# Constant matmuls on TensorE ahead of the token transposes of three layer norms

### What is the reference?

```python
for l in range(DEPTH):                                    # DEPTH = 2
    h = hybrid_mixer(x, l, w_in[l], ...)                  # z = x @ w_in[l], ..., merged @ w_out[l]
    x = layer_norm(DN_ALPHA * x + h, ln1_g[l], ln1_b[l])
    xf = x.reshape(B * S, D)
    idx, wts = route(xf, router_w[l], router_bias[l])     # 8 of 64 experts for each token
    y = (routed_experts(xf, idx, wts, expert_w_gate_up[l], expert_w_down[l])
         + shared_expert(xf, shared_w_gate_up[l], shared_w_down[l]))
    x = layer_norm(DN_ALPHA * x + y.reshape(B, S, D), ln2_g[l], ln2_b[l])
```

### What does the change do?

A helper multiplies a constant (`ident`, the 128x128 identity in float32) by 512 columns of the constants `cst`, also float32, into the bank that the next transposes will overwrite; nothing reads the products. It is called for even j, that is once for each token tile, after the bank has been acquired and before TensorE waits for `ln_done`: 5 and 4 times for tiles 0 and 1 ahead of layer 1's input projection, and 4 and 0 times behind each first norm. These are 17 matmuls in one execution.

```diff
+            def keep_warm(b, n):
+
+                for _ in range(n):
+                    mm(b[:], ident, cst[:, P:P + 512], start=True, stop=True)
+
             start = shorts = 0
             for l in range(L):
                 for task in PLAN:
...
                         else:
 
+                            if j % 2 == 0:
+                                keep_warm(b, ((5, 4), (4, 0))[i][t])
                             pe.wait_ge(ln_done, TT * (2 * l - 1 + i) + t + 1)
                         for c in range(4):
                             ins = nc.tensor.transpose(b[:, P * c:P * c + P], x_tok[:, t, 4 * (j % 2) + c::KD], ident)
```

### Where does the old version spend its time?

How to read it: one execution, slowest core, us unless ns; L and a number is a source line. 1 busy time by engine, 2 the same in 40 slices (tenths; PEclk the granted TensorE clock), 3 DMA queues, 4 the chain that set the end, 5 groups by cost and what they waited for, 6 DMA issues and landing times.

```text
span 1626.2 us, 21647 instructions
## 1 busy us (share of the span) xinstructions
PE 1540.6 (95%) x8770; PEld 960.6 (59%) x8770; DVE 517.1 (32%) x946; ACT 413.4 (25%) x653; POOL 332.8 (20%) x94
## 2 busy tenths in 40 slices
PE   4999899899999999999979989989999999999996
PEld 4989896744544544444478979946444444444442
DVE  2246563412222222222232575443222222222224
ACT  2446340211211211211236354311121121121121
POOL 3858581000000000000157575700000000000000
PEclk7999999899999999999989999989999999999998
DMA  8433347599999999879744243595999999996992
GB/s 255 173 129 131 126 176 319 221 398 426 424 411 412 418 409 410 358 315 410 317 146 156 104 156 123 189 372 214 423 427 412 419 417 406 415 415 249 416 416 83
DMA packets 79741, 495.86 MB, mean 305 GB/s; under 512 B 6080, under 2 KB 11456, under 8 KB 46656
## 3 DMA queue, kind: packets, MB, share of 16 engines
q1 hardware_dynamic: 72320, 487.31, 74.1%
q10 hardware_dynamic: 7360, 7.67, 1.5%
HBM read 493.92 MB, written 1.05 MB: 304 GB/s over the span
## 4 chain that ended last, share of the span: by engine, by line
PE 90%; DVE 6%; ACT 1%; ACTq 1%; DMA 0%; issue 0%; POOL 0%; SPq 0%; DVEq 0%
PE bank L1328 28%; PE bank L1171 17%; PE bank L1354 14%; PE bank L1283 8%; PE bank L1300 8%; PE bank L1241 4%; PE bank L1140 3%; PE bank L1258 2%; PE bank L1340 1%; PE bank L1315 1%; DVE arena L803 1%; PE bank L1249 1%; PE bank L1291 1%; ACT w_hi L573 1%; PE bank L1183 1%; DVE arena L804 1%
## 5 line engine op out<-in xcount | busy, mean ns | idle before, releaser
L504 POOL TENSOR_TENSOR w_lo<-ring_w,w_hi 128x2048 fp32r<-128x2048 f32 x64 | 298.7, 4674 | 709.1 <-ACT w_hi L573 696.2
L1171 PE MATMUL bank<-x_hi,w_hi 128*128 128x256 f32 x704 | 206.3, 293 | 21.7 <-DVE x_lo L929 12.2
L1171 PE MATMUL bank<-x_lo,w_hi 128*128 128x256 f32 x704 | 203.0, 288 | 0.0
L1171 PE MATMUL bank<-x_hi,w_lo 128*128 128x256 f32 x704 | 202.7, 288 | 0.0
L1328 PE MATMUL bank<-gu_a,arena 128*64 128x512 f32 x768 | 170.1, 595 | 0.0
L1328 PE MATMUL bank<-arena 128*64 128x512 f32 x768 | 170.1, 595 | 0.0
L1091 DVE TENSOR_TENSOR y_lo<-bank,y_hi 128x512 fp32r<-128x512 f32 x128 | 88.6, 692 | 227.5 <-ACT y_hi L698 227.5
L1079 DVE SCALAR_TENSOR_TENSOR hid<-hid,gate_s,bank 128x256 f32<-128x256 f32 x64 | 30.7, 480 | 404.9 <-ACT hid L689 404.9
L1171 PEld LDWEIGHTS bank<-x_hi,w_hi 128*128 128x128 f32 x704 | 139.0, 197 | 26.3 <-issue 22.8
L1171 PEld LDWEIGHTS bank<-x_lo,w_hi 128*128 128x128 f32 x704 | 139.0, 197 | 0.2
L1171 PEld LDWEIGHTS bank<-x_hi,w_lo 128*128 128x128 f32 x704 | 138.9, 197 | 0.0
(11 more groups left out here) (179 smaller groups left out, 2088.6 us busy)
## 6 DMA issues: line engine op xcount, KB each, us to landing
gu_a<-in_expert_w_gate_up SPq DMA_DIRECT2D x24, 4096.0 KB, 14.1
arena<-in_expert_w_gate_up SPq DMA_DIRECT2D x24, 4096.0 KB, 14.7
ring_w<-in_expert_w_gate_up SPq DMA_DIRECT2D x32, 2048.0 KB, 10.8
ring_w<-in_w_in SPq DMA_DIRECT2D x25, 2048.0 KB, 8.2
dn_a<-in_expert_w_down SPq DMA_DIRECT2D x24, 2048.0 KB, 12.3
arena<-in_expert_w_down SPq DMA_DIRECT2D x24, 2048.0 KB, 11.7
dn_c<-in_expert_w_down SPq DMA_DIRECT2D x16, 2048.0 KB, 11.9
ring_w<-in_w_out SPq DMA_DIRECT2D x4, 2048.0 KB, 8.4
```

The costliest lines, as they stand in the source:

```text
L504: pool.tensor_tensor(chunk_part(w_lo, n), chunk_in(n), chunk_part(w_hi, n).bitcast(F32), ALU.subtract).then_inc(w_lo_ready, 1)
L1171: ins = mm(b[:, S * c:S * c + S], lhs, rhs, start=(k == 0 and a + w == 0), stop=(k == KD - 1 and a == 1))
```

### What were the times without the change?

| | |
|---|---|
| median of 3 runs | 1628.69 us (1628.48 to 1630.86) |
| the profiled execution: its own time, its span | 1627.95 us, 1626.2 us |
| TensorE (PE) busy | 1540.6 us, 95% of the span |
| VectorE (DVE) busy | 517.1 us, 32% |
| ScalarE (ACT) busy | 413.4 us, 25% |
| GpSimd (POOL) busy | 332.8 us, 20% |
| mean granted TensorE clock | 0.973 of full |
| TensorE's share of the chain of waits that ended last | 90% |

### Did it help?

About level: a run takes 0.31% less time than it did.

| | before | after |
|---|---|---|
| median | 1628.29 us (8 runs, 1626.41 to 1630.86) | 1624.05 us (8 runs, 1622.09 to 1624.68) |
| ratio to before | | 0.9969, 95% interval 0.9960 to 0.9978 |
| profiled execution: its span | 1626.2 us | 1622.5 us |
| TensorE busy | 1540.6 us | 1549.6 us |
| mean granted clock | 0.973 | 0.984 |

The kernel became 4.2 us faster. The forecast was 9 us.

A forecast was written before the change was run, and what follows sets the result against it. It took TensorE's path as the bound, with half-clock stretches behind three norms; 3 us from layer 0, 4 from layer 1 and 2.5 from the second norm made 9 us less: 1619.5 us, 1615 to 1626 in 8 of 10 cases.

The forecast's parts named there:

- its two largest terms, those of the first norms: Behind the first norms, router and shared expert: about 3 us gained in layer 0 and 4 us in layer 1.
- That idle waits at the norms cost TensorE its clock, and constants keep it up: At three norms: TensorE waits 3.7 us or more, then its clock falls to half and stays there after work is back.
- The most that could come back: In the three half-clock stretches TensorE is busy about 9.6, 7.9 and 10 us; full clock returns at most 13.7 us.
- That four and five constant matmuls fit the waits: Ahead of the norms' transposes: one matmul costs 0.86 us, four take 3.5 us and five 4.3 us.
- That the constants delay the first tile's transposes, and the router by 1.2 us: In a first norm: tile 0's transposes move about 3 us later, ScalarE's gather copy goes first, router starts 1.2 us later.
- That the router and the shared expert then run at full clock, 3 us for layer 0 and 4 us for layer 1: Behind the first norms: router takes 3.5 us instead of 7.1; expert selection ends together with the shared expert's first half.
- the strongest on the other side: Between transposes and router: clock falls anyway in short gaps, only delays stay, about 1632 us; slower overall had chance 0.05.
- That the second norm gives 2.5 us: Ahead of layer 1's input projection: 2.5 us gained, where the projection's first 3.7 us run at half clock.
- That the expert loop passes the gain on: In the expert loop behind the norms: it is bound by TensorE, so the gain reaches the kernel's end.

### Why the prediction held in direction and missed in size

The measured 1624.05 us is within the range that was given, 1615 to 1626 us, and the forecast of 1619.5 us was 4.6 us too low: 4.2 us were gained of 9. The main cause of the small gain is at the two first norms: the constants delayed the router, the wait ahead of it grew to 1.53 us, and behind it the clock fell once more for 6.8 us. With that wait filled as well the kernel took 1618.0 us. The range held because it was wide; its two largest terms, those of the first norms, did not come true.

- **That idle waits at the norms cost TensorE its clock, and constants keep it up.** Right. Before, the clock fell to 0.50 during the wait for normalised tokens at the second norm and at layer 1's first norm, and in layer 0 during the 0.88 us wait ahead of the router just behind it; it came back 10 to 14 us later. With the waits filled it was at 1.00 through all of them. The most that could come back was put too low: TensorE was busy for 9.8, 7.8 and 11.1 us of these stretches, not 9.6, 7.9 and 10, so half of it is 14.4 us and not 13.7. Nor is it busy without a break ahead of the second norm, where it waits 1.41 us just before its last combines.
- **That four and five constant matmuls fit the waits.** Right. One matmul was put at 0.86 us and took 0.89 us; the waits for normalised tokens fell from 3.7 to 0.2 us and from 8.2 to 1.2 us.
- **That the constants delay the first tile's transposes, and the router by 1.2 us.** Right as a mechanism, too large in size. The wait ahead of the router grew from 0.88 to 1.53 us, now ended by ScalarE's copy. The router came 0.65 us later in layer 0 and 0.2 us earlier in layer 1, where before the second tile's transposes had run at half clock too. At full clock the delay costs 0.7 us for each first norm: 18.1 us from the out projection to the shared expert's second half with the constants ahead of the first tile and the router's wait filled, 17.4 us with them behind the first tile. With the transposes turned late and no constants the kernel took 1633.8 us instead of 1628.3, but there the half-clock stretches grew too.
- **That the router and the shared expert then run at full clock, 3 us for layer 0 and 4 us for layer 1.** This is the step that failed. The delay was priced as time on the path, and not as idle time in which the clock is lost again. With the change the clock fell 4 us after that wait began, in both layers, for 6.8 us, and router and shared expert's first half took 14.0 us instead of 15.1 to 15.4, not the 10.7 us of full clock. The two first norms gave 0.7 and 1.2 us in the profile. (The router alone, put at 3.5 us, takes 3.7 to 3.8 us at full clock.) Two more constants ahead of the router, which leave its start where it was, gave full clock and 1618.0 us. The first norms' constants put behind the first tile's transposes, where the wait really is, gave 1616.6 us. In all four first norms of these two profiles the clock held. This way of failing had been named as the strongest on the other side, at 1632 us; it came about, but later and for a shorter time than that figure assumed.
- **That the second norm gives 2.5 us.** The profile of the change has 2.4 us there, but the constants at the second norm alone moved the time by 0.6 us (ratio 0.9996, interval 0.9987 to 1.0005). So this term failed too. With the wait ahead of the projection filled as well it was 0.9 us (0.9983 to 1.0001). In both profiles with constants at the second norm alone the projection ran at full clock and the clock fell once more some 55 us later, for 3.4 us, where the kernel before had kept it. That the constants cause this fall is not shown: the same part of layer 0's mixer lost its clock in three of eight profiles, with the same code ahead of it in all. From the last combine to the end of layer 1's out projection three profiles without these constants took 270.6 to 271.0 us and five with them 268.2 to 270.0 us; the change's 2.4 us come from the shortest of the five.
- **That the expert loop passes the gain on.** Right, as far as these profiles show. Between layer 0's shared expert (308.10 and 308.06 us) and the last combine (813.88 and 813.84 us) the two profiles stay level, and layer 1's lead of 3.6 us behind its first norm is 3.7 us at the end.

Constants at the first norms alone gave 1623.3 us. So the change's gain is nearly all that of the first norms (4.9 us by the medians, 3.9 by the ratio), and less than half of the 11.7 us that 17 constants gave once they opened no longer wait ahead of the router.

The half clock is 0.50 and nothing between in every window that lies wholly in such a stretch. The Trainium skill, "TensorE: Matmul & The Clock Gate", section "What's actually happening", says so too: only two levels occur.

What stays open is why the same wait sometimes costs the clock and sometimes doesn't. Behind the unfilled wait of 1.52 us it fell in three of four first norms, and in one execution in layer 0 but not in layer 1; behind the 1.75 us ahead of the projection it fell in two of four profiles; behind 0.98 us in layer 0's mixer in three of eight. Behind the 0.88 us ahead of the router, with the wait before it filled, it held in both layers of one profile. The same section of the Trainium skill says that the window in which TensorE's activity is monitored runs freely and does not start with the kernel, so that the point at which the clock changes in a kernel's opening ramp differs from run to run. The traces agree in that equal code and equal waits end differently; that this is the reason was not isolated here.

### What carries over to other kernels?

Put work that only keeps the clock up exactly where the engine waits, behind everything that is ready: here 17 matmuls gained 4.2 us with those of the first norms ahead of eight ready transposes, and 11.7 us with them behind. Then follow the path to the next wait. A wait of 1.5 us shortly after a filled one was enough to lose the clock for 6.8 us, and the wait may be one that the filling made longer. And judge a kept clock by the time of the whole kernel in several runs: at the second norm one profile showed 2.4 us, and the medians 0.6 and 0.9 us.

### What did the runs show of the hardware?

- The clock falls late: with the change it fell 4.2 us after the idle time of 1.5 us began, when TensorE had been fully busy for 2.7 us. A group that runs at half clock need not be the one whose wait caused it.
- Stretches at half clock of the same place differ between profiles: at layer 0's first norm 10.3 us in one and 13.6 us in two others with the same code there, and none, 3.4 or 6.8 us behind the second norm with one and the same code.
- A wait of 0.98 us in layer 0's mixer was followed by 3.4 us at half clock in three of eight profiles.
- With the first tile's transposes turned late and no constants, the router started 2.5 us later in layer 0 and 1.7 us in layer 1, and the half-clock stretches became 6.7 and 3.4 us longer (17.0 us instead of 10.3 and 13.6).
